# Moving the attention steps within their slots in a two-layer decoder kernel

## The chip, the cores and the metric

The kernel runs on one core of one Trainium2 chip. The metric is the device time of one execution in microseconds.

## The reference, cut to what matters

Two layers, each: RMSNorm, one input projection of all 1056 tokens (1024 of a prompt, 8 x 4 of a decode batch) to 3328 columns, attention in one half of the width and a gated convolution in the other, an output projection, and a gated embedding.

```python
q, k, v, ga, bg, u, gc = branch_inputs(xp, g_norm[i], w_in[i], pos_p)   # u = cg * hc
oa = attn_prompt(q, k, v, sinks[i])          # window 128, blocks of 128 queries, sinks
yc = causal_conv(u_pad, conv_w[i], SEQ)      # depthwise, width 3
mix = concat([oa * silu(ga), bg * yc * silu(gc)]);  x = x + mix @ w_out
x = x + sigmoid(x @ w_pg) * (p_i @ w_pp)
```

All of it is float32; each operand is split into a high and a low part (hi, rest), and each product is three matmuls.

## The kernel before

Activations lie in SBUF with the features on partitions and tokens along the free axis. The input projection is 26 tiles of 128 output columns: k, four q, v, then four times (cg, hc, gc, bg), then four ga. A tile is done in three chunks of 352 tokens. One tile and chunk is a **slot**: slots 0 to 77 of a layer, 24 matmuls each (L420). The hc tiles are slots 21-23, 33-35, 45-47 and 57-59; each gc tile is the three slots behind its hc tile (24-26, 36-38, 48-50, 60-62), bg the next three, cg the three before hc. Four PSUM banks form a ring for the slots.

Each engine has its own instruction queue, written out by hand in slot order, and takes it strictly in that order. Between slots the attention is woven in. It has 16 **units** u per layer (8 blocks of queries x 2 head groups). A unit starts at slot `start_of(u)`, and its steps follow by fixed distances:

- start-3: ScalarE makes the high parts of q and k (L751 to L753, **split**), VectorE the low parts (L1063, L1066, `split_low`)
- start+0: TensorE the scores (L434); ScalarE copies them (L815, **cur**), VectorE masks them and takes the maximum (L1033 to L1039, `scores_of`)
- start+1: ScalarE the four exponentials (L739) and one more (L741), **exps**
- start+2: VectorE normalises (L1012 to L1014, `divide`)
- start+4: TensorE turns the probabilities (L443, **turn**), ScalarE copies them to `pw` (L811)
- start+5: VectorE makes their low part (L1074, `probs_low`, here **low**); GpSimd masks the result in two instructions (L376, L379)
- start+6: TensorE multiplies with v (L457, **pv**), behind the matmuls of its slot; ScalarE copies one half (L806)
- start+7: VectorE adds the halves (L1083, `take_o`)

GpSimd also prepares weights for each tile: scaling of the next tile (L397, four instructions) and the low part (L403, four), which waits for ScalarE's high part (L684) at the start of a tile. In each slot VectorE reads the ring bank (L1107 to L1118), and hc slots have the convolution behind it (L1154 to L1158), gc slots a multiplication (L1178); in gc and ga slots ScalarE computes SiLU (L795) once VectorE has read the bank. The exponential and SiLU need different activation tables (ACT_TABLE_LOAD). For u >= 2 pv waits for the masks, and they wait for low.

Of the kernel before, what the change touches and what calls it, by code (L numbers as in the profile page):

```python
# [29 lines left out]
P = 128  # L30
# [4 lines left out]
def hybrid_trunk(nc, x_prompt, x_sample, cache_k, cache_v, state_conv, p_prompt, p_sample, g_norm, w_in,  # L35
# [9 lines left out]
    NCH = 3  # L45
# [27 lines left out]
    FT = NA + 2 * KT  # L73


    BCAST, KC_TURN, SC_TURN, QPACK, V_TURN = (3, 2), 7, 8, 17, 19
    D0, AT0 = 20, 26
    TAILS = 70
    NU = 2 * NB + 2

# [1 line left out]

    def start_of(u):

        return AT0 + 12 * u // 5

    def at_slot(slot, **after):

# [6 lines left out]
    def count(l, u):  # L95

        return l * NU + 2 + u
# [11 lines left out]
    def loaded_count(w):  # L109
        return 16 * sum(loads_of(i) for i in range(w % 2, w + 1, 2))  # L110
# [24 lines left out]
    with ExitStack() as ctx:  # L135
# [218 lines left out]
        @block.gpsimd  # L354
        def _(pool):
            pool.memset(ident[:], 0.0).then_inc(S["pool_step"], 1)
            pool.memset(prev_mask[:], 1.0).then_inc(S["pool_step"], 1)
            pool.wait_ge(S["pool_step"], 2)
            pool.affine_select(out=ident[:], in_=ident[:], compare_op=ALU.not_equal, fill=1.0, base=0,
                               pattern=[[-1, P]], channel_multiplier=1).then_inc(const_made, 1)  # L360

            pool.affine_select(out=prev_mask[:], in_=prev_mask[:], compare_op=ALU.is_gt, fill=0.0, base=0,
                               pattern=[[1, P]], channel_multiplier=-1).then_inc(const_made, 1)

            pool.memset(ones[:], 1.0).then_inc(const_made, 1)
            pool.memset(neg[:], NEG).then_inc(const_made, 1)

            pool.memset(nr[:, 6, NB:NB + 1], 1.0).then_inc(const_made, 1)
            pool.wait_ge(S["g_in"], 16)

            def mask(l, u):

                n = l * (2 * NB - 2) + u - 2
                halves = pw[1 - l % 2]
                pool.wait_ge(S["pl_done"], l * 2 * NB + u + 1)
                pool.affine_select(out=halves[:, 0], in_=halves[:, 1], compare_op=ALU.is_ge, fill=0.0, base=0,  # L376
                                   pattern=[[0, 8], [1, P]], channel_multiplier=-1).then_inc(S["masked"], 1)
                pool.wait_ge(S["masked"], 2 * n + 1)
                pool.affine_select(out=halves[:, 1], in_=halves[:, 1], compare_op=ALU.is_gt, fill=0.0, base=0,  # L379
                                   pattern=[[0, 8], [-1, P]], channel_multiplier=1).then_inc(S["masked"], 1)  # L380

            def masks(l, f, parts):

                for part in parts:
                    for u in at_slot(NCH * (f - 2) + part, split=5):
                        if u >= 2:
                            mask(l, u)

            for l in range(DEPTH):
                for f in range(FT):  # L390
                    w = l * FT + f
                    s, n = w % 2, KT if f < NA + KT else KT + KP
                    pool.wait_ge(loaded[s], loaded_count(w))
                    if f < NA:
                        for k in range(0, n, 2):
                            part = stage[:, s, k:k + 2, :]
                            scaled = nc.gpsimd.tensor_tensor(part, part, gT[:, l, k:k + 2].rearrange("p (k a) -> p k a", a=1)  # L397
                                                             .to_broadcast([P, 2, P]), ALU.mult)
                        scaled.then_inc(w_scaled, 1)
                    masks(l, f, (1, 2, 3))  # L400
                    pool.wait_ge(w_hi, w + 1)
                    for k in range(0, n, 2):
                        rest = nc.gpsimd.tensor_tensor(ws[:, s, 1, k:k + 2, :], stage[:, s, k:k + 2, :],  # L403
                                                       ws[:, s, 0, k:k + 2, :].bitcast(F32), ALU.subtract)
                    rest.then_inc(w_lo, 1)
# [3 lines left out]
        def _(pe):  # L409
# [130 lines left out]
            for l in range(DEPTH):  # L540
# [3 lines left out]
                for f in range(NA):  # L544
                    w = l * FT + f
                    for c in range(NCH):
# [26 lines left out]
                                                         ident[0:2 * DB, 0:2 * DB])  # L573
                            mm.then_inc(S["sc_turned"], 1)
                        if s == V_TURN:
                            for g in range(g0 + 15, g0 + 18):
                                pe.wait_ge(free[g % 4], uses(g % 4, g + 1))
                            pe.wait_ge(S["kc_taken"], l + 1)
                            pe.wait_ge(S["sc_taken"], l + 1)
                            for b in range(NB):  # L580
                                nc.tensor.transpose(pS[:, b * P:(b + 1) * P], vraw[:, b * P:(b + 1) * P], ident[:])
                            mm = nc.tensor.transpose(pO[0:NS, 0:P], vraw[:, SEQ:T], ident[:])
                            mm.then_inc(S["v_turned"], 1)
# [87 lines left out]
        def _(sc):  # L671
# [51 lines left out]
            for l in range(DEPTH):  # L723
# [3 lines left out]
                for s in range(A_SLOTS):  # L727
# [4 lines left out]
                    freed = (free[g % 4], uses(g % 4, g + 1))  # L732
                    if c == 0 and w >= 1:
                        split_weights(w + 1)
                    for u in at_slot(s, exps=1):
                        sc.wait_ge(S["negm_done"], 2 * (count(l, u) + 1))
                        cb = combs[u % 2]
                        for t in range(4):
                            nc.scalar.activation(cb[:, t, :], cb[:, t, :], ACT.Exp, bias=st[:, 1, t:t + 1],  # L739
                                                 scale=SCALE, accum_out=st[:, 4, t:t + 1]).then_inc(S["exp_done"], 1)  # L740
                        nc.scalar.activation(st[:, 3, :], st[:, 2, :], ACT.Exp).then_inc(S["exp_done"], 1)  # L741
                    for u in at_slot(s, split=-3):
                        b, gg = u // 2, u % 2
                        own, other = slice(gg * HD, (gg + 1) * HD), slice((1 - gg) * HD, (2 - gg) * HD)
                        if u < 2:
                            sc.wait_ge(S["roped"], 5 * (l + 1))
                        else:
                            sc.wait_ge(S["scores_done"], count(l, u - 2) + 1)
                        tok = slice(b * P, (b + 1) * P)
                        key = slice(b % 2 * P, (b % 2 + 1) * P)  # L750
                        nc.scalar.activation(qst[own, gg, :, :], raw[m][own, :, tok], ACT.Copy).then_inc(S["qk_hi"], 1)  # L751
                        nc.scalar.activation(kst[own, gg, 0, key], kT[own, tok], ACT.Copy).then_inc(S["qk_hi"], 1)
                        nc.scalar.activation(kst[other, gg, 0, key], kT[own, tok], ACT.Copy).then_inc(S["qk_hi"], 1)  # L753
                    if s and A_TILES[(s - 1) // NCH][0] == "ga":

                        sums += 1
# [55 lines left out]
                    for u in at_slot(s, cur=0):  # L812
                        b = u // 2
                        sc.wait_ge(S["scores_done"], count(l, u) + 1)
                        nc.scalar.activation(combs[u % 2], pS4[:, :, b % 2 * P:(b % 2 + 1) * P], ACT.Copy).then_inc(S["cur_taken"], 1)  # L815
                    for gg in decode_at(s, 1):
                        sc.wait_ge(S["negm_done"], 2 * (l * NU + gg + 1))
                        flat = comb[:].rearrange("p a n -> p (a n)")[:, 0:P + NS]
                        nc.scalar.activation(flat, flat, ACT.Exp, bias=st[:, 1, 0:1], scale=SCALE,
                                             accum_out=st[:, 4, 0:1]).then_inc(S["exp_done"], 1)  # L820
                        nc.scalar.activation(st[:, 3, 0:1], st[:, 2, 0:1], ACT.Exp).then_inc(S["exp_done"], 1)
                    for gg in decode_at(s, 0):
                        sc.wait_ge(S["dcache_done"], 2 * l + gg + 1)
                        nc.scalar.activation(skt, pS[:, 0:P], ACT.Copy).then_inc(S["dcache_taken"], 1)
# [80 lines left out]
        def _(ve):  # L905
# [58 lines left out]
            for l in range(DEPTH):  # L964
# [121 lines left out]
                for s in range(A_SLOTS):  # L1086
                    f, c = s // NCH, s % NCH
                    kind, j, _ = A_TILES[f]
                    for u in at_slot(s, low=5):
                        probs_low(l, u)  # L1090
                    for gg in decode_at(s, 2):
                        decode_divide(l, gg)
                    for u in at_slot(s, norm=2):
                        divide(l, u)
                    for u in at_slot(s, o=7):
                        take_o(l, u)
                    behind(s)
                    g = g0 + s
                    src = bank(g)
# [44 lines left out]
                        V.tensor_copy(ptcp[0:NS, 1, 0:P], pT1[0:NS, P:2 * P]).then_inc(S["pt_taken"], 1)  # L1144
                    for gg in decode_at(s, 1):
                        decode_scores_of(l, gg)
                    for u in at_slot(s, split=-3):
                        split_low(l, u)
                    if kind == "hc":
# [10 lines left out]
                    if kind == "gc":  # L1160
# [15 lines left out]
                            V.tensor_copy(utail[:, j, 2:2 + NS].rearrange("p (b s) -> p b s", s=DS),  # L1176
                                          us[:, :, 2:2 + DS]).then_inc(S["tail_ready"], 1)
                        link(V.tensor_tensor(ytmp[:, c, :], ytmp[:, c, :], r, ALU.mult))  # L1178
                    for u in at_slot(s, scores=0):
                        scores_of(l, u)  # L1180
                behind(A_SLOTS)
                behind(A_SLOTS + 1)
                ve.wait_ge(S["mix_split"], (l + 1) * B_SLOTS)
# [112 lines left out]
```

## Time and profile before

| | us |
|---|---|
| median of 3 runs | 1196.7 (1196.37 to 1200.04) |
| profiled execution, its own time | 1196.7 |
| its span | 1194.9 |
| TensorE busy | 1152.0 (96%) |
| VectorE busy | 712.9 (60%) |
| ScalarE busy | 446.7 (37%) |
| GpSimd busy | 482.3 (40%) |

The span is the time from the first to the last instruction in the profile. The shares are means over the whole span; the attention is woven only into some 210 us of each layer's input projection (about 120 to 350 us, and 700 to 930 us).

### The profile page before, as it was taken

What the parts mean: (1) busy time and instruction counts of PE and PEld (TensorE: products, weight loads), DVE (VectorE), ACT (ScalarE), POOL (GpSimd) and SP (SyncE); (2) the same over time, 40 slices, a digit from 0 to 9 for tenths busy, and PEclk for the clock granted to TensorE, in tenths of its full rate; (3) what the DMA queues carried; (4) which work ended last, traced back from release to release, by engine and by line L of the source; (5) the groups of instructions that cost most, each with busy time, mean ns of one, the idle gap of its engine ahead of it and who ended that gap; (6) DMA issues with size and microseconds to landing.
All of it is one profiled execution on the core that took longest, in us unless ns stands there. A gap on an engine that the chain in (4) does not pass through costs nothing.

```text
span 1194.9 us, 18664 instructions
## 1 busy us (share of the span) xinstructions
PE 1152.0 (96%) x7302; PEld 1135.0 (95%) x7302; DVE 712.9 (60%) x1290; ACT 446.7 (37%) x965; POOL 482.3 (40%) x627
## 2 busy tenths in 40 slices
PE   5999998989999999999999999989898999999996
PEld 5999998989989999999999999989898999999996
DVE  2443778798854444466634466888886544445544
ACT  5312445445343222333321145464535322233333
POOL 3544335555554232332434333565565332322220
PEclk9999999999989999999999999999999999999999
DMA  8632110111112121111163211111011122111103
GB/s 210 182 85 64 34 40 18 36 37 36 36 36 62 52 65 52 44 45 45 36 178 90 72 37 36 36 36 36 28 44 31 31 75 67 54 55 44 45 1 145
DMA packets 127951, 70.44 MB, mean 59 GB/s; under 512 B 43156, under 2 KB 123860, under 8 KB 127832
## 3 DMA queue, kind: packets, MB, share of 16 engines
q1 hardware_dynamic: 122400, 61.33, 18.0%
q10 hardware_dynamic: 5464, 7.92, 2.7%
q8 instruction: 58, 0.95, 0.3%
q14 instruction: 29, 0.24, 0.1%
HBM read 59.10 MB, written 6.76 MB: 55 GB/s over the span
## 4 chain that ended last, share of the span: by engine, by line
PE 77%; DVE 11%; ACT 6%; issue 2%; POOL 2%; DMA 1%; ACTq 1%; DVEq 0%
PE ring L420 70%; PE aux L457 2%; DVE yc L1158 2%; DVE kst L1066 1%; DMA xnat<-in_x_prompt_dram 1%; PE aux L434 1%; DVE qst L1063 1%; ACT comb L739 1%; DVE st L1035 1%; ACT ptcp L739 1%; PE aux L443 1%; DVE up L1154 1%; DVE pw L1074 1%; DVE yc L1156 1%; ACT L795 1%
## 5 line engine op out<-in xcount | busy, mean ns | idle before, releaser
L420 PE MATMUL ring<-act,ws 128*128 128x352 f32 x6048 | 999.7, 324 | 1.0 <-DVE act L951 0.6
L420 PEld LDWEIGHTS ring<-act,ws 128*128 128x128 f32 x6048 | 971.0, 189 | 3.5 <-DVE act L951 0.9
L403 POOL TENSOR_TENSOR ws<-stage,ws 128x256 fp32r<-128x256 f32 x352 | 277.6, 820 | 540.1 <-ACT ws L684 539.8
L693 ACT ACTIVATE act<-tmp 128x352 fp32r<-128x352 f32 x120 | 59.7, 497 | 248.2 <-DVE tmp L1194 143.7
L397 POOL TENSOR_TENSOR stage<-stage,gT 128x256 f32<-128x256 f32 x208 | 138.1, 693 | 22.7 <-DMA stage<-in_w_in_dram 12.2
L684 ACT ACTIVATE ws<-stage 128x1024 fp32r<-128x1024 f32 (+1 forms) x84 | 91.6, 1091 | 85.5 <-PE ring L420 78.1
L944 DVE TENSOR_TENSOR act<-tmp,act 128x352 fp32r<-128x352 f32 x120 | 71.6, 596 | 52.7 <-ACT act L693 52.0
L376 POOL TENSOR_SCALAR_AFFINE_SELECT pw<-pw 128x1024 fp32r<-128x1024 f32 x28 | 31.8, 1137 | 107.2 <-DVE pw L1074 107.1
L1214 DVE TENSOR_TENSOR tmp<-ring,gate 128x352 f32<-128x352 f32 x48 | 25.2, 525 | 79.2 <-ACT gate L876 77.8
L1192 DVE TENSOR_TENSOR tmp<-ring,act 128x352 f32<-128x352 f32 x48 | 25.2, 525 | 66.9 <-PE ring L420 66.9
L420 PE MATMUL ring<-pT,ws 128*128 128x352 f32 x288 | 53.7, 322 | 0.0
L420 PEld LDWEIGHTS ring<-pT,ws 128*128 128x128 f32 x288 | 47.2, 188 | 0.0
L739 ACT ACTIVATE comb<-comb,st 128x128 f32<-128x128 f32 x64 | 25.0, 391 | 57.5 <-DVE st L1039 57.5
L795 ACT ACTIVATE gate<-gate 128x352 f32<-128x352 f32 x48 | 23.9, 497 | 56.5 <-DVE gate L1114 32.2
L739 ACT ACTIVATE ptcp<-ptcp,st 128x128 f32<-128x128 f32 x64 | 25.0, 391 | 45.6 <-DVE st L1039 45.6
L876 ACT ACTIVATE gate<-ring 128x352 f32<-128x352 f32 x48 | 22.3, 465 | 48.8 <-PE ring L420 48.8
L1107 DVE TENSOR_TENSOR raw<-ring,rb 128x352 f32<-128x352 f32 x24 | 12.5, 522 | 41.1 <-PE ring L420 41.1
L379 POOL TENSOR_SCALAR_AFFINE_SELECT pw<-pw 128x1024 fp32r<-128x1024 f32 x28 | 35.6, 1272 | 1.9
L434 PE MATMUL aux<-kst,qst 128*128 128x256 f32 (+1 forms) x256 | 36.0, 283 | 0.0
L1158 DVE SCALAR_TENSOR_TENSOR yc<-up,cwT,yc 128x352 f32<-128x352 f32 (+1 forms) x48 | 34.9, 726 | 1.7
L434 PEld LDWEIGHTS aux<-kst,qst 128*128 128x128 f32 x256 | 33.5, 190 | 0.0
L962 DVE TENSOR_TENSOR acc<-acc,yc 128x352 f32<-128x352 f32 x42 | 26.3, 626 | 11.9 <-ACT yc L886 11.9
(184 smaller groups left out, 998.6 us busy)
## 6 DMA issues: line engine op xcount, KB each, us to landing
stage<-in_w_in_dram SPq DMA_DIRECT2D x36, 512.0 KB, 3.8
stage<-in_w_in_dram SPq DMA_DIRECT2D x32, 256.0 KB, 3.8
stage<-in_w_pg_dram SPq DMA_DIRECT2D x16, 512.0 KB, 3.7
rot<-raw ACTq DMA_DIRECT2D x32, 132.0 KB, 2.4
stage<-in_w_out_dram SPq DMA_DIRECT2D x32, 128.0 KB, 2.8
stage<-in_w_out_dram SPq DMA_DIRECT2D x16, 256.0 KB, 3.1
out_dram<-xnat SPq DMA_DIRECT2D x8, 512.0 KB, 4.3
xnat<-in_x_prompt_dram SPq DMA_DIRECT2D x4, 512.0 KB, 7.6
```

The source lines that it names most:

```text
L376: pool.affine_select(out=halves[:, 0], in_=halves[:, 1], compare_op=ALU.is_ge, fill=0.0, base=0, pattern=[[0, 8], [1, P]], channel_multipl ...
L379: pool.affine_select(out=halves[:, 1], in_=halves[:, 1], compare_op=ALU.is_gt, fill=0.0, base=0, pattern=[[0, 8], [-1, P]], channel_multip ...
L397: scaled = nc.gpsimd.tensor_tensor(part, part, gT[:, l, k:k + 2].rearrange("p (k a) -> p k a", a=1) .to_broadcast([P, 2, P]), ALU.mult)
L403: rest = nc.gpsimd.tensor_tensor(ws[:, s, 1, k:k + 2, :], stage[:, s, k:k + 2, :], ws[:, s, 0, k:k + 2, :].bitcast(F32), ALU.subtract)
L420: mm = nc.tensor.matmul(out, ws[:, w % 2, wp, kw, :], x[:, xp, kx, cs], start=(i == 0 and wp == 0 and xp == 0), stop=(i == n - 1 and wp == 1))
L434: mm = nc.tensor.matmul(pS4[:, t, keys], qst[:, g, t, :], kst[:, g, part, keys], start=(part == 0), stop=(part == 1))
L684: nc.scalar.activation(ws[:, w % 2, 0, 0:n, :], stage[:, w % 2, 0:n, :], ACT.Copy).then_inc(w_hi, 1)
L693: nc.scalar.activation(dst, tmp[:, s % 2, :], ACT.Copy).then_inc(S["hi_out"], 1)
L739: nc.scalar.activation(cb[:, t, :], cb[:, t, :], ACT.Exp, bias=st[:, 1, t:t + 1], scale=SCALE, accum_out=st[:, 4, t:t + 1]).then_inc(S["ex ...
L795: nc.scalar.activation(gate[:, s % 2, :], gate[:, s % 2, :], ACT.Silu).then_inc(S["gate_out"], 1)
L944: V.tensor_tensor(dst, tmp[:, s % 2, :], hi.bitcast(F32), ALU.subtract).then_inc(done, 1)
L1158: link(V.scalar_tensor_tensor(ytmp[:, c, 0:n], up[:, c * CH + i:c * CH + i + n], w3[i], ytmp[:, c, 0:n], ALU.mult, ALU.add))
```

## The change

All moves are inside the slots of the input projection. Starts: 26, 28, 30, 33, 35, 38, 40, 42, 45, 47, 50, 52, 54, 57, 59, 62 become 25, 27, 30, 32, 35, 37, 40, 42, 45, 47, 50, 52, 55, 57, 60, 62. The decode steps and the turning of v come one slot earlier. On GpSimd the masks whose low is in the first slot of a tile go ahead of the scaling, behind the low parts of the tile before. On ScalarE exps and split go from the start of their slot behind SiLU and the copies. On VectorE low goes behind divide and take_o, and the scores go ahead of split_low and the convolution.

```diff
-    BCAST, KC_TURN, SC_TURN, QPACK, V_TURN = (3, 2), 7, 8, 17, 19
-    D0, AT0 = 20, 26
+    BCAST, KC_TURN, SC_TURN, QPACK, V_TURN = (3, 2), 7, 8, 17, 18
+    D0, AT0 = 19, 25
@@ start_of
-        return AT0 + 12 * u // 5
+        return AT0 + 5 * u // 2
@@ gpsimd, for each tile f
+                    masks(l, f, (0,))
                     pool.wait_ge(loaded[s], loaded_count(w))
...
-                    masks(l, f, (1, 2, 3))
+                    masks(l, f, (1, 2))
                     pool.wait_ge(w_hi, w + 1)
@@ tensor, s == V_TURN
-                            for g in range(g0 + 15, g0 + 18):
+                            for g in range(g0 + s - NCH, g0 + s):
@@ scalar, for each slot s
                         split_weights(w + 1)
-                    for u in at_slot(s, exps=1):
-                        sc.wait_ge(S["negm_done"], 2 * (count(l, u) + 1))
...
-                    for u in at_slot(s, split=-3):
...
                         nc.scalar.activation(combs[u % 2], pS4[:, :, b % 2 * P:(b % 2 + 1) * P], ACT.Copy).then_inc(S["cur_taken"], 1)
+                    for u in at_slot(s, split=-3):
...
                     for gg in decode_at(s, 1):
...
+                    for u in at_slot(s, exps=1):
+                        sc.wait_ge(S["negm_done"], 2 * (count(l, u) + 1))
...
@@ vector, for each slot s
-                    for u in at_slot(s, low=5):
-                        probs_low(l, u)
                     for gg in decode_at(s, 2):
                         decode_divide(l, gg)
                     for u in at_slot(s, norm=2):
                         divide(l, u)
                     for u in at_slot(s, o=7):
                         take_o(l, u)
+                    for u in at_slot(s, low=5):
+                        probs_low(l, u)
                     behind(s)
...
+                    for u in at_slot(s, scores=0):
+                        scores_of(l, u)
                     for u in at_slot(s, split=-3):
                         split_low(l, u)
                     if kind == "hc":
...
-                    for u in at_slot(s, scores=0):
-                        scores_of(l, u)
```

## Rows read from the trace of the kernel before

**Rows 1.** Waits of TensorE: total us, times, longest us

```profile
PE aux L457 <- POOL pw L379: 20.2, 7, 3.5
```

**Rows 2.** Timeline of GpSimd, slots 38 to 40: start us, us

```profile
202.15 1.31 POOL L376 TENSOR_SCALAR_AFFINE_SELECT pw<-pw 128x1024 fp32r<-128x1024 f32 x1 [10.05 <-DVE pw L1074]
...
205.11 3.15 POOL L403 TENSOR_TENSOR ws<-stage,ws 128x256 fp32r<-128x256 f32 x4 [0.33 <-ACT ws L684]
208.22 2.83 POOL L397 TENSOR_TENSOR stage<-stage,gT 128x256 f32<-128x256 f32 x4
```

**Rows 3.** Timeline of VectorE, slots 34 to 38

```profile
179.34 0.53 DVE L1154 TENSOR_TENSOR up<-tmp,yc 128x352 f32<-128x352 f32 x1
...
180.34 1.21 DVE L1158 SCALAR_TENSOR_TENSOR yc<-up,cwT,yc 128x352 f32<-128x352 f32 x2
...
183.00 1.39 DVE L1014 TENSOR_TENSOR ptcp<-ptcp,st 128x512 f32<-128x512 f32 x1
184.42 0.69 DVE L1083 TENSOR_TENSOR raw<-aux,ptcp 64x512 f32<-64x512 f32 x1
...
185.70 1.18 DVE L1063 TENSOR_TENSOR qst<-raw,qst 64x512 fp32r<-64x512 f32 x1
...
188.40 0.92 DVE L1154 TENSOR_TENSOR up<-tmp,yc 128x320 f32<-128x320 f32 x1
...
191.66 0.75 DVE L1033 COPY_PREDICATED comb<-prev_mask,aux 128x512 f32<-128x512 uint32 x1
...
193.44 0.52 DVE L1114 TENSOR_TENSOR gate<-ring,rb 128x352 f32<-128x352 f32 x1
...
196.41 0.69 DVE L1014 TENSOR_TENSOR comb<-comb,st 128x512 f32<-128x512 f32 x1
...
198.91 0.53 DVE L1114 TENSOR_TENSOR gate<-ring,rb 128x352 f32<-128x352 f32 x1
199.47 0.69 DVE L1063 TENSOR_TENSOR qst<-raw,qst 64x512 fp32r<-64x512 f32 x1
...
200.82 0.53 DVE L1178 TENSOR_TENSOR yc<-yc,rb 128x352 f32<-128x352 f32 x1
201.38 0.69 DVE L1074 TENSOR_TENSOR pw<-aux,pw 128x512 fp32r<-128x512 f32 x1
```

**Rows 4.** Timeline of TensorE from 200 us

```profile
204.83 2.07 PE L457 MATMUL aux<-pw,vsa 128*128 128x512 f32 x4 [3.46 <-POOL pw L379]
...
246.52 1.12 PE L434 MATMUL aux<-kst,qst 128*128 128x256 f32 x8
...
251.29 1.09 PE L457 MATMUL aux<-pw,vsa 128*128 128x512 f32 x4
...
256.04 0.60 PE L443 MATMUL aux<-ident,comb 128*128 128x128 f32 x4
256.40 4.06 PE L420 MATMUL ring<-act,ws 128*128 128x352 f32 x24
```

**Rows 5.** Busy time by stretch: stretch, length, PE, PEld, DVE, ACT, POOL, granted clock

```profile
207.01:270.87 63.86, 60.41 (x370) 58.81 (x369) 52.52 (x100) 32.26 (x89) 36.14 (x43) 0.95 0.12 34
...
204.80:207.00 2.20, 2.17 (x6) 1.67 (x7) 2.08 (x5) 1.93 (x5) 1.89 (x3) 0.50 0.00 0
...
782.30:785.00 2.70, 2.66 (x16) 2.44 (x17) 2.56 (x6) 2.42 (x7) 2.39 (x3) 1.00 0.00 0
```

**Rows 6.** Timeline of ScalarE, slots 36 and 37

```profile
193.55 0.40 ACT L739 ACTIVATE comb<-comb,st 128x128 f32<-128x128 f32 x1 [8.04 <-DVE st L1039]
...
195.32 1.28 ACT L795 ACT_TABLE_LOAD   x1
196.61 0.50 ACT L795 ACTIVATE gate<-gate 128x352 f32<-128x352 f32 x1
197.14 0.59 ACT L806 ACTIVATE ptcp<-aux 64x512 f32<-64x512 f32 x1
```

More of the change, by code:

```diff
@@ L734, in _ @@
                         split_weights(w + 1)
-                    for u in at_slot(s, exps=1):
-                        sc.wait_ge(S["negm_done"], 2 * (count(l, u) + 1))
[L737 to L741, printed above, removed]
-                    for u in at_slot(s, split=-3):
[L743 to L753, printed above, removed]
                     if s and A_TILES[(s - 1) // NCH][0] == "ga":
@@ L815, in _ @@
                         nc.scalar.activation(combs[u % 2], pS4[:, :, b % 2 * P:(b % 2 + 1) * P], ACT.Copy).then_inc(S["cur_taken"], 1)
+                    for u in at_slot(s, split=-3):
+                        b, gg = u // 2, u % 2
+                        own, other = slice(gg * HD, (gg + 1) * HD), slice((1 - gg) * HD, (2 - gg) * HD)
+                        if u < 2:
+                            sc.wait_ge(S["roped"], 5 * (l + 1))
+                        else:
+                            sc.wait_ge(S["scores_done"], count(l, u - 2) + 1)
+                        tok = slice(b * P, (b + 1) * P)
+                        key = slice(b % 2 * P, (b % 2 + 1) * P)
+                        nc.scalar.activation(qst[own, gg, :, :], raw[m][own, :, tok], ACT.Copy).then_inc(S["qk_hi"], 1)
+                        nc.scalar.activation(kst[own, gg, 0, key], kT[own, tok], ACT.Copy).then_inc(S["qk_hi"], 1)
+                        nc.scalar.activation(kst[other, gg, 0, key], kT[own, tok], ACT.Copy).then_inc(S["qk_hi"], 1)
                     for gg in decode_at(s, 1):
@@ L821, in _ @@
                         nc.scalar.activation(st[:, 3, 0:1], st[:, 2, 0:1], ACT.Exp).then_inc(S["exp_done"], 1)
+                    for u in at_slot(s, exps=1):
+                        sc.wait_ge(S["negm_done"], 2 * (count(l, u) + 1))
+                        cb = combs[u % 2]
+                        for t in range(4):
+                            nc.scalar.activation(cb[:, t, :], cb[:, t, :], ACT.Exp, bias=st[:, 1, t:t + 1],
+                                                 scale=SCALE, accum_out=st[:, 4, t:t + 1]).then_inc(S["exp_done"], 1)
+                        nc.scalar.activation(st[:, 3, :], st[:, 2, :], ACT.Exp).then_inc(S["exp_done"], 1)
                     for gg in decode_at(s, 0):
```

## The prediction

> **What bounds the kernel now.** I read the page's busy shares first: TensorE is busy 96% of the span, so only its idle time and a slow clock can be won. The view of the waits by engine then says where that idle time is: seven waits of pv (L457) for the mask, 20.2 us in all [rows 1]; the rest of TensorE's idle time lies at the two ends of the span, away from the change. The timeline shows them as a pattern: one in each gc/bg passage, always at the pv 12 slots later than the last, for u = 3, 8 and 13 (3.46, 3.45 and 2.77 us in the first layer). The releaser named is GpSimd, but GpSimd itself had been idle for 10.05 us before that mask, waiting for low on VectorE [rows 2]. Low ran at 201.38, just as TensorE finished the matmuls of slot 39 (204.83 - 3.46 = 201.37) [rows 3, 4]. Low to pv takes 204.83 - 202.15 = 2.7 us from the mask's start, 3.4 us from low's. So VectorE is late, and what decides the time is how late it is when it reaches low.
>
> Why late: VectorE read bank 36 at 193.44, when TensorE was already six microseconds past that slot. TensorE's slot is 3.8 us plus what is woven in: scores with their group 251.29 - 246.52 = 4.77, pv with its group 256.04 - 251.29 = 4.75, turn 0.36 [rows 4]. A period of 12 slots with five units is then 12 x 3.85 + 5 x 2.25 (0.96 + 0.93 + 0.36) = 57.4 us, but it took 63.86 [rows 5]: 3.46 is the wait, 2.9 is the clock, which was granted at 0.50 (1.2 GHz) right behind it. After the wait at 782 us it stayed at 1.00 [rows 5], so a wait costs its length plus 0 to 3 us; I take 2.
>
> **Prices.** VectorE's steps, quiet and while GpSimd works [rows 3]: split_low 1.35 (199.47 to 200.82) or 2.7 (185.70 to 188.40); the convolution chain 2.2 (179.34 to 181.55) or 3.26 (188.40 to 191.66); scores 1.8 (191.66 to 193.44), take_o 0.65, low 0.65, bank read 0.5, divide 1.1 or 1.8 (its long step is 0.69 or 1.39), gate product 0.55. ScalarE: exps 1.77 (193.55 to 195.32), a table load 1.28, SiLU 0.5, the copy behind pv 0.6 [rows 6], the copy behind turn and cur the same.
>
> **The change part by part.** No instruction of work is added or removed; the matmuls, VectorE's steps and GpSimd's masks cost the same. Only order and waits change, and ScalarE's table loads.
>
> *Start slots.* u0, 1, 3, 5 start a slot earlier, u12 and u14 one later; u15 still ends at slot 69, so ga finds its inputs as before: 0 us. Decode and the v turn one slot earlier: there VectorE waits for TensorE, not the other way, so 0 us; without that cover a slip would cost at most one slot, 3.8 us.
>
> *Scores ahead of the convolution.* In a slot with nothing late, VectorE now waits for cur, 1.8 us behind the group, less its 0.5 read: 1.3 us idle. It frees exps up to 5 us sooner; ScalarE stood 8.04 us in front of exps [rows 6], but had little to do.
>
> *Exps behind SiLU.* This is the expensive part. In a gc slot SiLU waits for VectorE's bank read. Before, exps did not. Before: from read 36 to read 37 took 198.91 - 193.44 = 5.5 us, to low 201.38 - 193.44 = 7.9 [rows 3]. After, in slot 48, where the units' starts are the old ones: read 0.5, SiLU 0.5, copy behind pv 0.6, table load 1.28, exps 1.77, divide 1.1, take_o 0.65, gate product 0.55, with handovers of about 0.2: read 49 at 7.15. Then split, now also behind SiLU: read 0.5, SiLU 0.5, copy behind turn 0.6, the split's first two copies 0.9, so split_low starts at 9.8 where it could at 7.7; with 1.35 + 0.55 low stands at 11.7. That is 3.8 later than before; I take 3.6. VectorE does in sum the same work up to read 48, so its lateness there is kept.
>
> Four more switches per layer follow: a gc tile now goes SiLU, exp, SiLU, exp instead of exp, SiLU, exp (three tiles, two more each, six; the first gc tile, where decode has moved ahead, saves two). That is eight loads in all, 30 to 38. Each took 1.28 us and SiLU began 0.01 us behind it [rows 6]. The Trainium skill (ScalarE: Activation LUTs, "Table sets: the hidden batching unit") tells one to batch by set, which speaks against this change, and prices a switch at about 2.66 us with a drain; the trace shows no drain here. By the page's price each of those chains would be 1.38 us longer.
>
> *Low behind divide and take_o.* Where all three meet (slots 32, 37, 42, ...: every fifth), low comes 1.1 + 0.65 us later. In a gc slot with exps before it (36, 61), even an unlate VectorE gives read, SiLU, two copies, load, exps, divide, take_o, low, mask = 0.5+0.5+1.2+1.28+1.77+1.1+0.65+0.65+2.7 = 10.4 us against the two groups to pv, 5.1 + 4.8 = 9.9. So pv waits 0.5 us plus VectorE's lateness.
>
> *Masks.* A mask whose low is in a tile's first slot now goes behind the rest of the weights (3.15 us) [rows 2], before the scaling. At u6 and u11 (low in slots 45, 57) the mask can start only about 7.0 and 8.7 us behind the end of group 44 and 56, so pv waits 0.35 and 1.15 us. The masks that looked late before were not queued [rows 2], so nothing is won.
>
> **The sum.** I walked the three queues slot by slot through each hc/gc passage with the prices above, the longer ones where GpSimd works.
> - Slots 32 to 41. Zero is the end of group 31. Divide(u2) starts at 4.25, read 32 at 6.7, read 33 at 11.6, divide(u3) at 15.35, read 34 at 17.25, low(u2) at 21.4 (pv at 36 waits 0.65), read 35 at 22.05, read 36 at 27.6, 3.9 behind its group. Exps(u4) end at 32.85, low(u3) at 35.4: pv at 38 waits 3.45. VectorE then waits 3.7 us for exps(u5), which stand behind SiLU of slot 38; low(u4) is late and its mask stands behind 3.15 + 2.83 us of GpSimd's weight work: pv at 41 waits 2.35.
> - Slots 44 to 51. pv at 46 waits 0.35; pv at 51 waits 3.45 + 3.6 - 0.35 = 6.7.
> - Slots 56 to 63. 1.15 at pv 58, 3.3 at pv 61, 1.0 at pv 63.
>
> Together 6.45 + 7.05 + 5.45 = 18.95 us a layer, 37.9 in two, against 20.2 before: +17.7. Waits of over 2 us go from six to eight: +4 us of clock. Upper value: 1196.7 (the profiled execution's own time, which is also the median) + 21.7 = 1218.4. With all VectorE prices at their quiet values, the first passage has 2.65, the second 6.2, the third 3.85, small ones none: 25.4 in two layers, +5.2: 1201.9. The timeline shows VectorE's steps in these slots mostly stretched, so I go three quarters of the way: **1214 us**. The likeliest case's own range is 1201 to 1230; more if a fourth wait of a passage appears.
>
> **Rivals.**
> *Faster.* ScalarE no longer stands before exps, so its copies come sooner; VectorE's own waits for them go away and low comes in time. If all pv waits go, 1196.7 - 20.2 - 12 of clock = 1164; if half, 1180. For it: VectorE has 63.86 - 52.52 = 11.3 us not busy per period [rows 5], more than the 3.46 needed. Against: in slots 36 to 38 it is busy almost without gap, and new waits for exps arise just there. It decides where VectorE reads bank 36 or 48 less than 1 us behind its group; it read bank 36 six behind. 0.20.
> *Nothing measurable.* The added waits fall where VectorE catches up during pv's wait anyhow, and the moved units give back as much: 1193 to 1200. 0.10.
> *The table switch costs its drain.* Four chains a layer 1.38 us longer each: 1214 + 11 = 1225. The rows show no gap behind a load. 0.04. The page named above is its source.
> My forecast has the rest, 0.66.
>
> A measurement here tells apart about 0.3%, 3.6 us. Faster 0.20, same 0.10, slower 0.70. The range 1182 to 1231 takes in the forecast's ends, no change and the half gain, and leaves out the full gain.
>
> **What would show it.** In the profile after: L457's waits near 38 us and ten or more times; a longest one over 5 us; 38 table loads; waits of VectorE's L1012 for ScalarE (L741) of 2 to 4 us in slots 37, 39, 49, 62; of L1063 for ScalarE about 2 us in slot 49; ScalarE's wait in front of exps much below 8 us; exps between two SiLUs in slots 36, 48 and 61. The prediction is wrong if VectorE reads banks 36, 48 and 60 nearly on time, for then low is in time at u8, or if the clock falls for long stretches behind waits above 5 us.

## The result and the profile after

The changed kernel takes 1228.6 us (median of 4 runs, 1225.5 to 1232.6) against 1196.5 before (4 runs): ratio 1.027, 95% interval 1.0226 to 1.0316. It is slower by 32 us, as forecast in direction and place; the forecast was 1214, the range to 1231, so the measured change is nearly double the 17.5 us forecast.

Waits of the kernel after (engine and line, releaser: total us, times, longest us). L458 is pv, L1013 the start of divide, L582 the turn of v; [rows 1] has pv's line before:

```profile
DVE st L1013 <- ACT st L822: 67.0, 24, 4.5
...
PE aux L458 <- POOL pw L379: 45.3, 16, 7.4
...
PE aux L582 <- issue: 3.3, 1, 3.3
```

pv now waits 45.3 us where it waited 20.2, and VectorE waits 67.0 us for exps, 24 times. Before, that line had:

```profile
DVE st L1012 <- ACT st L741: 8.2, 10, 0.9
```

TensorE's timeline of the first layer shows where; the second layer repeats it within 0.1 us except for one wait (2.77 here, 1.31 there):

```profile
191.22 1.19 PE L458 MATMUL aux<-pw,vsa 128*128 128x512 f32 x4 [1.07 <-POOL pw L379]
205.34 2.07 PE L458 MATMUL aux<-pw,vsa 128*128 128x512 f32 x4 [3.90 <-POOL pw L379]
223.43 1.21 PE L458 MATMUL aux<-pw,vsa 128*128 128x512 f32 x4 [2.77 <-POOL pw L379]
235.06 1.19 PE L458 MATMUL aux<-pw,vsa 128*128 128x512 f32 x4 [1.39 <-POOL pw L379]
259.50 1.19 PE L458 MATMUL aux<-pw,vsa 128*128 128x512 f32 x4 [0.41 <-POOL pw L379]
280.90 1.22 PE L458 MATMUL aux<-pw,vsb 128*128 128x512 f32 x2 [7.37 <-POOL pw L379]
334.88 2.08 PE L458 MATMUL aux<-pw,vsb 128*128 128x512 f32 x4 [3.11 <-POOL pw L379]
349.81 1.20 PE L458 MATMUL aux<-pw,vsb 128*128 128x512 f32 x4 [3.31 <-POOL pw L379]
```

These are pv in slots 36, 38, 41, 43, 48, 51, 61 and 63. The longest was worked out most closely. VectorE and ScalarE in slots 48 to 50 of the kernel after, in two views:

```profile
266.03 0.53 DVE L1115 TENSOR_TENSOR gate<-ring,rb 128x352 f32<-128x352 f32 x1
...
270.86 0.16 DVE L1013 TENSOR_TENSOR st<-st 128x4 f32<-128x4 f32 x1 [2.29 <-ACT st L822]
...
273.28 0.52 DVE L1115 TENSOR_TENSOR gate<-ring,rb 128x352 f32<-128x352 f32 x1
275.70 0.69 DVE L1064 TENSOR_TENSOR qst<-raw,qst 64x512 fp32r<-64x512 f32 x1 [1.90 <-ACT kst L808]
...
277.62 0.69 DVE L1075 TENSOR_TENSOR pw<-aux,pw 128x512 fp32r<-128x512 f32 x1
```

```profile
258.07 1.28 ACT L777 ACT_TABLE_LOAD   x1
266.58 0.50 ACT L777 ACTIVATE gate<-gate 128x352 f32<-128x352 f32 x1 [7.23 <-DVE gate L1115]
267.11 0.59 ACT L788 ACTIVATE ptcp<-aux 64x512 f32<-64x512 f32 x1
267.71 1.28 ACT L820 ACT_TABLE_LOAD   x1
269.01 0.40 ACT L820 ACTIVATE ptcp<-ptcp,st 128x128 f32<-128x128 f32 x1
```

The same banks in the kernel before:

```profile
257.15 0.52 DVE L1114 TENSOR_TENSOR gate<-ring,rb 128x352 f32<-128x352 f32 x1
...
262.76 0.53 DVE L1114 TENSOR_TENSOR gate<-ring,rb 128x352 f32<-128x352 f32 x1
...
265.23 0.69 DVE L1074 TENSOR_TENSOR pw<-aux,pw 128x512 fp32r<-128x512 f32 x1
```

Read one view against the other. VectorE reads bank 48 at 266.03; only then SiLU can run (266.58), then the copy, the table load, exps, and VectorE stands 2.29 us for them. Bank 49 is read 7.25 us after bank 48 (the prediction had 7.15; before it was 5.61, and 5.5 between banks 36 and 37 [rows 3]). The split, behind SiLU too, costs 1.90 more, and low starts 11.6 us after the read (predicted 11.7; before it was 8.1, and 7.9 behind read 36). Of the table loads only the one for exps lies in this chain: the load for SiLU at 258.07 was over long before VectorE's read let SiLU start.

The clock has its share. Mean granted clock before and after, from the view of the cores:

```profile
core 0: 1194.9 us, clock 0.988
```

```profile
core 0: 1227.1 us, clock 0.984
```

By an estimate that takes TensorE as busy all the time, lost to the clock are (1 - 0.988) x 1194.9 = 14.3 and (1 - 0.984) x 1227.1 = 19.6 us. So the account of the profiled executions is 25.1 us of pv waits + 3.3 for v + 5.3 of clock = 33.7, against 32.2 of span. The 3.3 us for v are of this execution more than of the change: here VectorE waited 14.9 us for the transfers into `rot`, against 3.6 in the profile before. Six kernels below with the v turn in the same slot had at most 4.0 us of these waits and none for v; `a_scores_last` had 14.6 us and 3.3 for v. `c_best2`, with the v turn in its old slot, had 14.1 us and none for v. The code up to there is the same in these kernels; why the executions differ is not known.

The stretch behind the longest wait, as in [rows 5]:

```profile
280.90:283.50 2.60, 2.60 (x9) 2.11 (x9) 2.46 (x6) 0.84 (x2) 2.16 (x3) 0.50 0.00 0
283.50:287.00 3.50, 3.50 (x15) 3.50 (x14) 1.21 (x2) 3.21 (x10) 3.50 (x6) 0.55 0.25 68
```

A granted clock of 0.50 is TensorE's 1.2 GHz level.

### The profile page after: what moved, and what is told of

Its sections match the earlier page's. It is cut to its first block, busy times and chain, and to the rows that moved or that the text cites. A ratio compares the mean times of both kernels' runs of the same rounds, so it can differ in the third digit from the quotient of the medians.

```text
span 1227.1 us, 18672 instructions
## 1 busy us (share of the span) xinstructions
PE 1155.2 (94%) x7302; PEld 1134.0 (92%) x7302; DVE 718.1 (59%) x1290; ACT 455.9 (37%) x973; POOL 485.3 (40%) x627
## 4 chain that ended last, share of the span: by engine, by line
PE 75%; DVE 12%; ACT 5%; POOL 4%; issue 2%; DMA 1%; ACTq 1%; DVEq 0%
PE ring L421 68%; PE aux L458 2%; DVE yc L1161 2%; PE aux L435 1%; POOL ws L404 1%; DVE kst L1067 1%; DMA xnat<-in_x_prompt_dram 1%; POOL pw L376 1%; POOL pw L379 1%; DVE qst L1064 1%; DVE up L1157 1%; PE aux L444 1%; DVE yc L1159 1%; DVE st L1036 1%; DVE pw L1075 1%
## 5 line engine op out<-in xcount | busy, mean ns | idle before, releaser
L404 POOL TENSOR_TENSOR ws<-stage,ws 128x256 fp32r<-128x256 f32 x352 | 284.9, 841 | 579.1 <-ACT ws L685 579.1
L398 POOL TENSOR_TENSOR stage<-stage,gT 128x256 f32<-128x256 f32 x208 | 135.9, 683 | 22.6 <-DMA stage<-in_w_in_dram 12.2
L376 POOL TENSOR_SCALAR_AFFINE_SELECT pw<-pw 128x1024 fp32r<-128x1024 f32 x28 | 34.0, 1213 | 97.6 <-DVE pw L1075 97.6
L458 PE MATMUL aux<-pw,vsb 128*128 128x512 f32 x56 | 19.2, 464 | 27.9 <-POOL pw L379 27.6
L1013 DVE TENSOR_TENSOR st<-st 128x4 f32<-128x4 f32 x32 | 5.8, 181 | 67.2 <-ACT st L822 67.0
L788 ACT ACTIVATE ptcp<-aux 64x512 f32<-64x512 f32 x32 | 19.0, 592 | 58.8 <-PE aux L458 58.5
L458 PEld LDWEIGHTS aux<-pw,vsb 128*128 128x128 f32 x56 | 11.1, 216 | 31.5 <-POOL pw L379 30.2
L458 PE MATMUL aux<-pw,vsa 128*128 128x512 f32 x64 | 21.7, 456 | 17.6 <-POOL pw L379 17.6
L1064 DVE TENSOR_TENSOR qst<-raw,qst 64x512 fp32r<-64x512 f32 x32 | 27.9, 873 | 10.1 <-ACT kst L808 9.3
```

The lines of the kernel that those rows point to most:

```text
L458: mm = nc.tensor.matmul(pO, v_of(m, b - which, g), pw[m][:, which, 4 * part:4 * part + 4, :].rearrange("p a n -> p (a n)"), start=(which = ...
L1064: V.tensor_tensor(qst[other, gg, :, :], raw[m][own, :, tok], qst[own, gg, :, :].bitcast(F32), ALU.subtract).then_inc(S["qk_lo"], 1)
```

## The experiments

Times are medians; the kernel before had 1197 to 1197.5 beside them. Four kernels undo a part of the change or price a piece of it, first.

**Exps alone back ahead of SiLU** (`a_exps_front`), in the changed kernel:

```diff
                         split_weights(w + 1)
+                    for u in at_slot(s, exps=1):
...
                     for gg in decode_at(s, 1):
...
-                    for u in at_slot(s, exps=1):
```

> The changed kernel with one move undone: ScalarE's exps go back ahead of SiLU and the copies; start slots, masks, low, scores and split stay as changed. Theory (exps behind SiLU make VectorE wait a round trip of read, SiLU, copy, table load, exps in every gc slot): VectorE's waits of L1013 for ScalarE fall from 67 us to under 20, the pv wait of slot 51 falls from 7.4 us to about 5 (the split behind SiLU still costs its 2), those of slots 38 and 63 to about 2 or less, the sum of pv waits from 45 to 20 to 30 us, 30 table loads, and the time from 1228.6 to 1203 to 1214 us. Rival (low behind divide and take_o, or the start slots, are the cause): within 5 us of 1228.6, pv waits still over 40 us.

Measured 1203.9 us, ratio to before 1.0056 (1.0039 to 1.0074). Of 32 us this one move gives back 25 (3.3 of the 26.7 us between the profiled executions are the v turn's wait, which is not there). Its waits:

```profile
PE aux L458 <- POOL pw L379: 24.1, 9, 5.1
```

The slot 51 wait fell to 5.12 as worked out, and VectorE's waits for exps (L1013) from 67.0 to 1.6 us. The 30 loads expected were wrong: there are 38, since with the new starts exps stand between SiLUs of other gc slots as well. The rival is out as the main cause.

**Both of ScalarE's moves undone** (`a_act_front`): split also goes back, behind exps.

> The changed kernel with both of ScalarE's moves undone: exps and then split go back ahead of SiLU. Theory: what is left over in the kernel with exps alone moved back (pv waits 24.1 us, that of slot 51 5.1 us) holds 2 us per gc passage of VectorE waiting for the split; the slot 51 wait falls to 3.2 to 3.6, the sum to 17 to 21 us and the time from 1203.9 to 1194 to 1201 us. Rival (split's place does not matter): sum 23 to 25 us, time 1201 to 1207.

Measured 1192.2 us, ratio 0.9962 (0.9945 to 0.9979): faster than the kernel before. VectorE in the same slots, where nothing is waited for from read 48 to low:

```profile
256.71 0.52 DVE L1115 TENSOR_TENSOR gate<-ring,rb 128x352 f32<-128x352 f32 x1
...
259.28 0.16 DVE L1013 TENSOR_TENSOR st<-st 128x4 f32<-128x4 f32 x1
...
261.70 0.52 DVE L1115 TENSOR_TENSOR gate<-ring,rb 128x352 f32<-128x352 f32 x1
262.25 0.69 DVE L1064 TENSOR_TENSOR qst<-raw,qst 64x512 fp32r<-64x512 f32 x1
...
264.17 0.69 DVE L1075 TENSOR_TENSOR pw<-aux,pw 128x512 fp32r<-128x512 f32 x1
```

Low comes 7.5 us after read 48 instead of 11.6, and the pv wait of slot 51 is 3.07 (3.2 to 3.6 expected). ScalarE's two moves are thus the whole loss, 36 us, and the other moves together a gain of 5. The time is below the 1194 to 1201 expected; I had not expected that gain. This kernel has 38 table loads too (`b_starts` as well), so the new starts alone bring the eight new loads, and these are not what made the change slow. Split's move was only undone behind that of exps, never made or undone alone.

**Exps late in the kernel before** (`b_exps_late`), the one move made alone:

> The kernel before with one move made: exps go behind SiLU, the copies and cur in their slot; all else as before, split too. Theory: the pv waits of slots 39, 51 and 63 grow by about 1.5 to 2 us each (table load and SiLU now in front of exps, VectorE stands for it), and further gc units get waits: the sum of pv waits from 20.2 to 30 to 40 us, 38 table loads, time 1196.5 to 1206 to 1220 us. Rival (the position of exps alone is harmless, the combination with the new starts does it): pv waits 18 to 23 us, time within 4 us of before.

Measured 1206.3 us, ratio 1.0074 (1.0053 to 1.0096). The direction holds, the size of the waits does not:

```profile
PE aux L457 <- POOL pw L379: 25.0, 8, 4.3
```

The three waits of a layer grew by 0.7 to 0.9 us each, less than the 1.5 to 2 expected, the sum stayed below the 30 to 40 expected, and there are 42 loads. The mean clock fell from 0.988 to 0.981, which by the estimate above is 8.6 us. With 4.8 of waits that is 13.4 against 10.5 of span, so the estimate is too high, but by it the clock has the larger part. The same move costs 25 us in the changed kernel and 9 here; what makes it dearer there was not separated.

**SiLU replaced by exp** (`a_silu_exp`), to price the table loads:

```diff
-nc.scalar.activation(gate[:, s % 2, :], gate[:, s % 2, :], ACT.Silu)
+nc.scalar.activation(gate[:, s % 2, :], gate[:, s % 2, :], ACT.Exp)
```

> The changed kernel with SiLU replaced by exp, so that ScalarE never changes its table within the input projection; the gate is then exp(g) in place of SiLU(g), and the order of everything stays. It prices the table loads alone. Theory: the load is 1.28 of the 7.2 us from bank read 48 to bank read 49, so that distance falls to about 6 us, the pv wait of slot 51 from 7.4 to about 6, all pv waits from 45 to about 35, time 1213 to 1221 us. Rival (a drain comes with every switch, 2.66 us in all): the distance falls to about 4.6 us, pv waits to under 28, time 1200 to 1210. Second rival (loads are hidden): within 3 us of 1228.6.

Measured 1214.8 us, ratio 1.0148 (1.0125 to 1.017): 13.8 us less than with the loads, pv waits 36.9, the one of slot 51 6.07. VectorE's reads of banks 48 and 49:

```profile
260.62 0.52 DVE L1115 TENSOR_TENSOR gate<-ring,rb 128x352 f32<-128x352 f32 x1
266.60 0.52 DVE L1115 TENSOR_TENSOR gate<-ring,rb 128x352 f32<-128x352 f32 x1
```

5.98 us apart, against 7.25 with the load: 1.27 us, the load's own 1.28 and nothing beside it. The drain rival is out, and so is the one that all loads are hidden. Of the 12.2 us between the two profiled executions 8.4 are pv waits and 3.3 the v turn's wait, which is not there and which no SiLU stands near. So the price of the loads may be nearer 9 than 13.8 us.

**Low ahead of divide and take_o** (`a_low_first`), in the changed kernel:

> The changed kernel with one move undone: VectorE's low goes back ahead of divide and take_o. Theory: low is only bought 1.8 us sooner where it shares a slot with divide (slots 32, 37, 42, 47, 52, 57, 62), but there it also no longer stands behind the wait for exps, which in slots 37 and 62 is 2 to 4 us: pv waits of slots 38 and 63 fall by 3 us or more each, the one of slot 51 (low in slot 50, no divide there) stays at 7.4; sum from 45 to 30 to 36 us, time 1210 to 1221 us. Rival (low's order does not matter since VectorE's total work does): within 4 us of 1228.6.

Measured 1222.8 us, ratio 1.0217 (1.0199 to 1.0234), a little outside what was expected. The mask's wait of slot 38 (3.90) is gone, and pv waits there 1.48 us for take_o instead; the one of slot 63 is gone too. But TensorE met the next late low with a longer wait:

```profile
220.10 2.07 PE L458 MATMUL aux<-pw,vsa 128*128 128x512 f32 x4 [6.47 <-POOL pw L379]
277.96 1.22 PE L458 MATMUL aux<-pw,vsb 128*128 128x512 f32 x2 [7.77 <-POOL pw L379]
```

The wait moved on from slot 38 to slot 41 (2.77 before it, 6.47 now), the one of slot 51 grew from 7.37 to 7.77, and the mean clock is 0.976, the second lowest of the profiled executions. In sum the waits for the masks fell from 45.3 to 36.9 (with 3.0 for take_o beside them), the time only by 6.

**The starts alone** (`b_starts`), in the kernel before; **the old starts** (`a_starts_old`), in the changed one:

```diff
-    D0, AT0 = 20, 26
+    D0, AT0 = 19, 25
-        return AT0 + 12 * u // 5
+        return AT0 + 5 * u // 2
```

> The kernel before with only the start slots changed (decode and v turn a slot earlier too). Theory: VectorE's work between two slots is the same in sum, so the starts do nothing by themselves: pv waits 17 to 24 us, time within 4 us of before. Rival (the new starts put more units' steps into hc slots and are a cause of their own): pv waits over 28 us, time 1204 or more.

Measured 1208.9 us, ratio 1.0104 (1.0064 to 1.0145), pv waits 30.1, both as the rival had them: the starts are no neutral part. Its reason, more steps in hc slots, is not what the trace shows. In slot 37 low now found its copy not made: TensorE turned at 188.18, but ScalarE's copy came at 195.84, behind the exps, load and SiLU of the first gc slot. Over the kernel low waits 31.8 us for its copies, before it was 12.3:

```profile
196.54 0.69 DVE L1074 TENSOR_TENSOR pw<-aux,pw 128x512 fp32r<-128x512 f32 x1 [2.07 <-ACT pw L811]
```

> The changed kernel with only the start slots (and decode and the v turn) as before. It asks whether the starts, which alone cost the kernel before 11.5 us, cost the changed kernel the same. Theory (the lateness of VectorE at the gc tiles is what counts, and with the old starts exps stand in the first gc slot of all three passages, as they do in slot 48): each passage gets the 7.4 us wait of slot 51, the one of slots 32 to 41 loses its several smaller waits; pv waits 38 to 50 us, time 1217 to 1232, about as the changed kernel. Rival (the starts' price simply adds): pv waits about 35 us, time 1215 to 1218.

Measured 1227.2 us, ratio 1.027 (1.0242 to 1.0298), pv waits 42.7, as the theory had it: in the changed kernel the starts are worth nothing measurable. The waits of the first layer stand at 7.06, 7.37 and 4.54 us in the three passages; the third is smaller than expected. The prices of the parts do not add.

**The scores** in both directions: early, alone, in the kernel before (`b_scores_early`), and late in the changed one (`a_scores_last`):

```diff
+                    for u in at_slot(s, scores=0):
+                        scores_of(l, u)
                     for u in at_slot(s, split=-3):
                         split_low(l, u)
...
-                    for u in at_slot(s, scores=0):
-                        scores_of(l, u)
```

> The kernel before with only VectorE's scores moved ahead of split_low and the convolution. Theory: ScalarE's wait of 8 us in front of exps goes, but it was no one's bound; VectorE pays up to 1.3 us for cur where it is not late and gets back at most the 0.7 us it waited for the copies: pv waits 17 to 24 us, time within 4 us of before. Rival (exps earlier free the copies, low comes in time): pv waits under 12 us, time 1186 or less.

Measured 1191.3 us, ratio 0.9957 (0.9942 to 0.9971), pv waits 17.2. More than the 4 us allowed, less than the rival. The three waits a layer of 2.8 to 3.5 us became four or five of 0.8 to 2.6, and the mean clock rose to 0.992.

> The changed kernel with only VectorE's scores moved back behind split_low and the convolution. In the kernel before, the early scores alone won 6 us by letting exps start sooner. Theory: here exps stand behind SiLU and so behind VectorE's bank read, early scores can free nothing in gc slots, but behind hc slots they still do, so undoing them costs 0 to 8 us: 1228 to 1237. Rival (early scores are a cost here, since VectorE waits for cur): 1218 to 1226.

Measured 1239.0 us, ratio 1.0354 (1.031 to 1.0397): 10.4 us worse than the change and 2 above what was expected; pv waits 49.9. Early scores are a gain in both kernels. How much of it is ScalarE's earlier exps, and how much that split_low falls elsewhere against GpSimd's work, is open: in the kernel before the median of its second instruction (L1066) fell from 590 to 289 ns.

**Aiming at low itself** (`c_best1`): scores early, the two copies ahead of SiLU, low a slot sooner.

```diff
-                    for u in at_slot(s, low=5):
-                        probs_low(l, u)
...
+                    for u in at_slot(s, low=4):
+                        probs_low(l, u)
                     if 1 <= f < 6 and c == 1:
```

> The kernel before with three moves that aim at low itself: scores ahead of split_low and the convolution, ScalarE's two copies (behind pv and behind turn) ahead of SiLU, and low one slot sooner, right behind the bank read of slot start+4 and so ahead of split_low and the gc product. Theory (pv waits because VectorE reaches low late, and by what stands in front of it): low comes 1.9 us sooner in the three gc passages and another 0.5 to 1 us by the copies, so waits of 3.5 fall to about 1, the sum from 20.2 to 4 to 9 us, the clock stays full, time 1174 to 1186 us. Rival (VectorE is simply saturated there and any order gives the same): pv waits over 15 us, time within 5 us of before.

Measured 1203.8 us, ratio 1.0057 (1.0035 to 1.0079): slower. Two lines of its waits tell why, and VectorE's rows in slots 39 and 40:

```profile
PE aux L457 <- DVE raw L1083: 19.3, 4, 5.0
...
PE aux L457 <- POOL pw L379: 8.4, 8, 1.5
```

```profile
211.19 0.69 DVE L1074 TENSOR_TENSOR pw<-aux,pw 128x512 fp32r<-128x512 f32 x1 [2.26 <-ACT pw L802]
...
212.63 2.23 DVE L1066 TENSOR_TENSOR kst<-kT,kst 64x128 fp32r<-64x128 f32 x2
...
216.02 0.69 DVE L1083 TENSOR_TENSOR raw<-aux,ptcp 64x512 f32<-64x512 f32 x1
```

The masks are in time (8.4 us in all), but pv of the next unit needs take_o of this one (L1083), which is now the late step: 4.95 us. Low asked for its copy a slot sooner, and VectorE stood 2.26 us for it.

**Two last tries** for a better kernel: scores early and the copies ahead of SiLU in the kernel before (`c_best2`), and the changed kernel with exps, split and the copies ahead of SiLU (`c_best3`).

> The kernel before with scores early (1191.3 us alone) and ScalarE's copies behind pv and behind turn ahead of SiLU; low and the starts as before. Theory: take_o and low find their copies done, VectorE's waits for them go, and low is 0.5 to 1 us sooner, without the wait for take_o that low in slot start+4 brought: pv waits 17.2 to 8 to 14 us, time 1184 to 1190. Rival (the copies were there in time): 1190 to 1193.

Measured 1189.2 us, ratio 0.9941 (0.9923 to 0.9959), pv waits 16.1. It is the fastest version, but not told apart from early scores alone, and its waits are above the 8 to 14 us expected.

> The changed kernel with exps and split back ahead of SiLU (1192.2 us) and the two copies ahead of SiLU as well. Theory: as with the old starts, 0.5 to 1 us less for each pv that waits, pv waits 18.0 to 10 to 15 us, time 1186 to 1191. Rival: 1191 to 1194.

Measured 1192.1 us, ratio 0.9967 (0.9948 to 0.9986), pv waits 19.3: the copies' place gives nothing here. The rival was right.

## Why the prediction was right, and where it missed

- **The bound** (VectorE reaches low late; GpSimd only passes it on): held for the long waits. GpSimd stood idle 12.74 us for low before the mask of slot 51, and 10.17 us before that of slot 63. VectorE read bank 36 at 194.98, 4.8 us behind the end of its group (191.22 - 1.07 = 190.15; the walk had 3.9). Slot 43 is the exception, below.
- **Exps and split behind SiLU**: held, to 0.1 us in slots 48 to 50, and undoing them gives back all of the loss (36 us). The walk gave slots 36, 38, 41, 51 and 61 as 0.65, 3.45, 2.35, 6.7 and 3.3; measured 1.07, 3.90, 2.77, 7.37 and 3.11.
- **Masks behind the weights' low part**: 0.35 and 1.15 us were priced for slots 46 and 58. Neither wait is there. But low in slot 42 (u5) is in a tile's first slot as well, and the prediction left that unit out. Its mask did stand behind the weights' low part, until 2.4 us after low was done, and pv of slot 43 waited 1.39:

```profile
229.18 0.67 DVE L1075 TENSOR_TENSOR pw<-aux,pw 128x512 fp32r<-128x512 f32 x1
```

```profile
228.95 3.34 POOL L404 TENSOR_TENSOR ws<-stage,ws 128x256 fp32r<-128x256 f32 x4 [5.57 <-ACT ws L685]
232.24 1.09 POOL L376 TENSOR_SCALAR_AFFINE_SELECT pw<-pw 128x1024 fp32r<-128x1024 f32 x1
```

So the mechanism is there and the units were wrong. The mask of slot 41 was held up by weight work for only 0.3 us (low done at 220.56, mask at 220.84). The masks' move was not run alone.
- **The sum**: the term that was mis-sized is that of the pv waits, 37.9 us in the full walk, 45.3 measured. Missing are mainly the wait of slot 43 (1.39) and 2.3 us in slot 63 (1.0 priced, 3.31 measured), per layer. In slot 62 VectorE stood 4.50 us for exps behind SiLU, where the prediction had 2 to 4:

```profile
344.92 0.16 DVE L1013 TENSOR_TENSOR st<-st 128x4 f32<-128x4 f32 x1 [4.50 <-ACT st L822]
```

I then took three quarters of the way up from a quiet walk, because VectorE's steps looked mostly stretched; the full walk (1218.4) was nearer, but not for its prices. In the profile after, divide's long step ran quiet (means 692 and 709 ns over its two tiles, before 937 and 1104), while split_low kept its length (873 and 491 ns for its two lines, before 852 and 495). So the waits came out longer although part of the work ran shorter than the full walk had it. The range's upper end of 1231 lies 2.4 us above the measured time; that it held is in part luck.
- **Starts at 0 us**: wrong by themselves (+11.5 us in the kernel before), right in the changed kernel (1.4 us, within the noise). I had summed VectorE's work per slot and left out where ScalarE's copies fall.
- **v turn at 0 us**: in the first layer it waited 3.3 us, because VectorE stood 4.54 us for the rotation's transfer; in the second it did not. One slot less of cover costs only where VectorE comes late out of the rotation, as in this execution; the bound named was 3.8.
- **Early scores as a small cost**: wrong sign. They gain 6 us before and 10 after.
- **Table loads**: 38, as counted. But with the new starts there are 38 whether exps stand early or late, and `a_act_front`, which has them all, is as fast as the kernel before: the eight new ones are not the loss. The page's drain was not seen (above), so the rival of 1225 us was near the measured time for a wrong reason. The Trainium skill (ScalarE: Activation LUTs, "Table sets: the hidden batching unit") is borne out in its rule to batch by set, since taking all 30 loads out of the input projection won 9 to 13.8 us. The same page's 2.66 us a switch (section "What ACT_TABLE_LOAD costs") is not: 1.27 us measured.

## What to carry to other kernels

A step put behind a wait in its engine's queue does no harm while the engine waited for is early, and makes a round trip once that engine is late: ask of each such step whether the engine waited for will itself wait for that step. An engine 60% busy over the span can be much fuller in one stage (VectorE 52.52 of 63.86 us [rows 5]), and there order within a slot, with no instruction added, was worth up to 36 us. Removing the longest wait can hand it to the next late step, and the prices of two moves do not add, so run moves in pairs as well as one by one.

## What the runs showed of the hardware that was not expected

A smaller sum of waits can go with a larger loss to the clock. With exps late in the kernel before, pv waits rose 4.8 us but the time 9, at a mean clock of 0.981 against 0.988. With low first, the sum of waits fell, two of them are 6.5 and 7.8 us, and the clock fell from 0.984 to 0.976 (0.976 to 0.982 over its four executions, 0.978 to 0.987 over those of the changed kernel). With early scores, waits of about 2 us left it at 0.992. Behind one wait of 2.02 us it stayed at 1.00, behind one of 2.58 us it was granted at 0.50:

```profile
202.50:205.00 2.50, 2.42 (x14) 2.21 (x15) 2.36 (x6) 2.23 (x5) 2.01 (x4) 1.00 0.00 0
...
840.80:843.00 2.20, 2.12 (x6) 1.63 (x7) 2.10 (x5) 1.92 (x3) 1.71 (x4) 0.50 0.00 0
```

These are busy times by stretch for the kernel with early scores, the clock in the third column from the right. Behind a wait of 2.12 us, in the same execution (266.40 to 269.00), it was 0.63, and in the kernel before it had stayed full behind 3.46 us once [rows 5], so the length of the wait alone does not decide it.
